# A trunk step on eight cores: sixteen convolution taps on TensorE and fifteen on VectorE, part of the work on GpSimd, and attention heads mixed in pairs

## The diff under test

- Convolution: TensorE takes 16 taps (4 packs of 4), VectorE 15, these on the 358 main columns alone. The 48 context columns of the 15 taps go to GpSimd: one multiplication of 15 x 48, four additions that halve it, and one of the bias.
- The low half of the layer's input tokens (`input_low`, 376 columns for each chunk) moves from VectorE to GpSimd. The DMA of these tokens is issued later, behind the first shifted copies.
- Heads are mixed in pairs, with the outputs transposed from the start (`o_part`), so that the later transposition (`turn_outputs`) is gone. The softmax denominators are spread over the partitions by two small matmuls for each pair.
- Between the layers 3 + 10 filler matmuls in place of 6 + 14; the first unit of layer 1 takes its products with `y_hi` ahead of those with `y_lo`.
- The order of the last projection units, and the slots of the cache copies: the last four are issued only once the last four weight units have been rounded.

```diff
-FILL = (6, 14)
+FILL = (3, 10)
-PACKS = 5
+PACKS = 4
+CTX_STEPS = 6
-COPY_AT = {n: 1 + (n >= 12) for n in range(4, U_Z0)} | ...
+COPY_AT = {n: 1 + (n == 9 or n >= 12) for n in range(4, U_Z0)} | ...
-COPY1_AT = {1, 5, 9, 55, 57, 59, 61, 70, 73, 76, 77, 78, 79, 80, 81, 83}
+COPY1_AT = {1, 3, 5, 55, 57, 59, 62, 66, 71, 74, 77}
+OUT_TICK = {2 * j + 3: j for j in range(KC)}
+GATES = ((0, 1), (2, 3), (4, 5), (6,), (7,))
...
 # sync
+                if n == 4:
+                    sp.dma_start(res[:, :, :], d["xy"]).then_inc(xy_in, 16)
                 load_unit(n + LAND)
-                if n == 1:
-                    sp.dma_start(res[:, :, :], d["xy"]).then_inc(xy_in, 16)
...
-            copy_next(len(COPIES))
+            for left in range(3, -1, -1):
+                sp.wait_ge(hi_done, UNITS - left)
+                copy_next(1)
...
 # tensor, project(r)
+                    if r == 0:
+                        pe.wait_ge(y_hi_done, k + 1)
+                        at = slice(c * HALF, (c + 1) * HALF)
+                        for x, w in ((y_hi, w_hi), (y_hi, w_lo), (y_lo, w_hi)):
+                            if x is y_lo:
+                                pe.wait_ge(y_lo_done, k + 1)
+                            for (a, size), out in zip(rows(b), outs):
+                                mm = pe.matmul(out[0:size, :], x[:, k, a:a + size], w[:, n % RING, at],
+                                               start=k == 0 and x is y_hi and w is w_hi, stop=False)
+                        continue
...
 # tensor, turn_probs(h)
+                if h % 2:
+                    pe.wait_ge(share_done, h // 2 + 1)
+                    for par in range(2):
+                        mm = pe.matmul(B[6][par * HD:(par + 1) * HD, SHARE_COLS],
+                                       share[0:NOWN, h - 1 + par:h + par].to_broadcast([NOWN, HD]),
+                                       ident[0:NOWN, 0:NOWN], start=True, stop=True)
...
 # tensor, mix(j)
                 for at, (g, col, n) in enumerate(PT_CHUNKS):
-                    v = v12[:, g - 1, cols] if g else v0[0:n, at, cols]
-                    mm = pe.matmul(o_cols(h), probsT[0:n, h % 2, at, :], v, start=at == 0, stop=at == NPT - 1)
+                    for par in range(2):
+                        h = 2 * j + par
+                        cols = slice(h * HD, (h + 1) * HD)
+                        v = v12[:, g - 1, cols] if g else v0[0:n, at, cols]
+                        mm = pe.matmul(o_cols(j)[par * HD:(par + 1) * HD, :], v, probsT[0:n, par, at, :],
+                                       start=at == 0, stop=at == NPT - 1)
...
 # tensor, the end
             project_out(4)
-            turn_outputs(3)
             project_out(5)
-            project_out(6)
-            project_out(7)
+            project_out(6, (0,))
+            project_out(7, (0,))
+            project_out(6, (1,))
+            project_out(7, (1,))
...
 # gpsimd
+            def context_taps(j):
+                if j >= 2:
+                    pool.wait_ge(conv_done, j - 1)
+                if j == 0:
+                    pool.wait_ge(vec_in, 16)
+                pool.wait_ge(u_done, 2 * j + 2)
+                row = u_in[:, j, CTX0 + PE_TAPS:NU]
+                x = bass.AP(row.tensor, row.offset, [list(row.ap[0]), [1, DVE_TAPS], [CLASSES, NCTX]])
+                ...
+                pool.tensor_tensor(prod[:, 0:DVE_TAPS, :], x, vec[:, j, PE_TAPS:W].unsqueeze(2).to_broadcast([P, DVE_TAPS, NCTX]),
+                                   ALU.mult).then_inc(ctx_tap, 1)
+                add(prod[:, 0:7, :], prod[:, 0:7, :], prod[:, 8:15, :])
+                add(prod[:, 0:4, :], prod[:, 0:4, :], prod[:, 4:8, :])
+                add(prod[:, 0:2, :], prod[:, 0:2, :], prod[:, 2:4, :])
+                add(prod[:, 0, :], prod[:, 0, :], prod[:, 1, :])
+                add(acc[:, j % 2, NM:NM + NCTX], prod[:, 0, :], vec[:, j, V_DWB:V_DWB + 1].to_broadcast([P, NCTX]))
+            def input_low(k):
+                pool.wait_ge(xy_hi_done, k + 1)
+                pool.tensor_tensor(y_lo[:, k, LIVE], res[:, k, LIVE], y_hi[:, k, LIVE].bitcast(F32), ALU.subtract)\
+                    .then_inc(xy_lo_done, 1)
+            for j in range(KC):
+                context_taps(j)
+                input_low(j)
...
 # vector, taps(j)
-                    for part, (at, size, x0, step) in enumerate(((0, NM, M0, 1), (NM, NCTX, CTX0, CLASSES))):
-                        ...
-                        dve.wait_ge(tap, 2 * (j * DVE_TAPS + i - 1) + part + 1)
-                        dve.scalar_tensor_tensor(out=a, in0=x, scalar=scale, in1=a, op0=ALU.mult, op1=ALU.add).then_inc(tap, 1)
+                    x, a = u_in[:, j, M0 + w:M0 + w + NM], acc[:, j % 2, 0:NM]
+                    ...
+                    dve.wait_ge(tap, j * DVE_TAPS + i)
+                    dve.scalar_tensor_tensor(out=a, in0=x, scalar=scale, in1=a, op0=ALU.mult, op1=ALU.add).then_inc(tap, 1)
```

More of the change, by code:

```diff
@@ L183 @@
 COPY_RUNS = 64
-COPY_AT = {n: 1 + (n >= 12) for n in range(4, U_Z0)} | {n: 1 for n in range(U_Z0, U_OUT0)} \
+COPY_AT = {n: 1 + (n == 9 or n >= 12) for n in range(4, U_Z0)} | {n: 1 for n in range(U_Z0, U_OUT0)} \
     | {n: n % 2 for n in range(U_OUT0, U_L1)}
-COPY1_AT = {1, 5, 9, 55, 57, 59, 61, 70, 73, 76, 77, 78, 79, 80, 81, 83}
+COPY1_AT = {1, 3, 5, 55, 57, 59, 62, 66, 71, 74, 77}
 YTURN_AT = {2: 0, 3: 1}
@@ L237, in build @@
             ident_rep = sb("ident_rep_sb", [P, IB], where=lay0)
-            spare = sb("spare", [P, 256], where=lay0)
+            prod = sb("prod", [P, DVE_TAPS, NCTX], where=lay0)
             x_hi = sb("x_hi", [P, KC, NX], F32R, lay0)
@@ L278, in build @@
             mask_p = sb("mask_p_sb", [P, NS], where=lay1)
-            o_tok = sb("o_tok", [P, D], where=lay1)
+            o_part = sb("o_part", [P, KC, NOWN], where=lay1)
+            share_T = sb("share_T", [P, 2, NOWN], where=lay1)
             y_tok = sb("y_tok", [P, D], where=lay1)
@@ L329, in build @@
         tap = sem("tap")
+        ctx_tap = sem("ctx_tap")
         bands_done = sem("bands_done")
@@ L356, in build @@
         res_done = sem("res_done")
+        y_hi_done = sem("y_hi_done")
         y_done = sem("y_done")
@@ L388, in build @@
         o_out = sem("o_out")
-        ot_done = sem("ot_done")
+        weighted = sem("weighted")
         mid_done = sem("mid_done")
@@ L467, in build, with o_cols @@
         PAIRS = KC // 2
-        def o_cols(h):
-            return B[2][0:NOWN, h % 4 * HD:(h % 4 + 1) * HD]
+        def o_cols(j):
+            return B[2][:, j % 2 * NOWN:(j % 2 + 1) * NOWN]
         tick_slot = {i: r for r, i in HEAD_AT.items()}
@@ L477, in keys_taken @@
             return max(i + 1 for s, i in STRIP.items() if s[0][0] == "k" and new_slot[i] < slot)
-        def ot_bank(u):
-            return B[7]
+        SHARE_COLS = slice(NPT * NOWN, (NPT + 1) * NOWN)
         users = [(r, 0, ("y", h), yt_out, h + 1) for r, h in YTURN_AT.items()]
@@ L487, in build @@
         users += [(r, 4, ("value", t), value_out, t + 1) for r, t in VALUE_AT.items()]
-        users += [(r, 5, ("out", u), mid_done, u + 1) for r, u in OT_AT.items()]
         users.sort(key=lambda x: x[:2])
@@ L495, in _ @@
             copies = iter(COPIES)
+            assert sum(COPY_AT.values()) + len(COPY1_AT) + 4 == len(COPIES)
             def copy_next(count):
@@ L988, in turn_probs, with mix @@
                                       ident[0:NOWN, 0:NOWN])
+                if h % 2:
[4 more added lines that the diff above has]
+                                       ident[0:NOWN, 0:NOWN], start=True, stop=True)
                 mm.then_inc(pt_done, 1)
-            def mix(h):
-                pe.wait_ge(pt_out, h + 1)
-                slot = tick_slot[h + 2]
+            def mix(j):
+                pe.wait_ge(pt_out, 2 * j + 2)
+                slot = tick_slot[2 * j + 3]
                 pe.wait_ge(ss_out, sum(x < slot for x in score_slot))
                 pe.wait_ge(new_out, keys_taken(slot))
[L997 to L1001, removed]
-                for at, (g, col, n) in enumerate(PT_CHUNKS):
-                    v = v12[:, g - 1, cols] if g else v0[0:n, at, cols]
-                    mm = pe.matmul(o_cols(h), probsT[0:n, h % 2, at, :], v, start=at == 0, stop=at == NPT - 1)
+                if j:
+                    pe.wait_ge(o_out, j)
+                if j % (KC // 2) == 0:
+                    pe.wait_ge(evac, STEP[("v2", j // 4)] + 1)
+                for at, (g, col, n) in enumerate(PT_CHUNKS):
+                    for par in range(2):
[4 more added lines that the diff above has]
+                                       start=at == 0, stop=at == NPT - 1)
                 mm.then_inc(av_done, 1)
@@ L1022, in gather_sample, with project_out @@
                 mm.then_inc(pick_done, 1)
[L1024 to L1033, removed]
+            def project_out(x, parts=(0, 1)):
                 n, (u, half) = U_OUT + x, divmod(x, 2)
-                if u % 2 == 0 and half == 0:
```

(103 more changed lines are left out.)

6 lines of the change are left out of this document (removed).

## What the kernel has to compute

```python
def conv_mixer(x, buf, w_in, dw_w, dw_b, ln_g, ln_b, w_out):      # layer 0
    h = jnp.einsum('btd,de->bte', x, w_in)                        # 1024 -> 3 x 1024
    a, gl, z = jnp.split(h, 3, axis=-1)
    u = a * jax.nn.sigmoid(gl)
    u_all = jnp.concatenate([buf.astype(u.dtype), u], axis=1)
    c = lax.conv_general_dilated(u_all, dw_w[:, None, :], ..., feature_group_count=E_CONV)   # depthwise, 31 taps
    c = layer_norm(c + dw_b, ln_g, ln_b)
    y = jax.nn.silu(c) * jax.nn.silu(z)
    return jnp.einsum('bte,ed->btd', y, w_out), u_all[:, -(CONV_WIDTH - 1):]

def dilated_attn_mixer(x, kv_bufs, p0, w_in, w_out):              # layer 1
    h = jnp.einsum('btd,de->bte', x, w_in)                        # q, k, v of three dilated groups, and z
    ...                                                           # 16 heads of 64; windows (128,1), (512,4), (2048,16)
    o = jnp.einsum('btgh,btghe->bthe', wgt.astype(o.dtype), o).reshape(B, T, E_ATTN)
    return jnp.einsum('bte,ed->btd', o * jax.nn.silu(z), w_out), new_kv

x = layer_norm(ALPHA * x + mixer(x), norm_g[i], norm_b[i])        # after each layer
```

## The kernel as it stood

| quantity | value |
| --- | --- |
| time, median of 3 runs | 495.2 us (493.44 to 496.54) |
| time of the profiled execution | 495.94 us |
| its span, slowest core | 494.2 us (cores 486.3 to 494.2) |
| granted TensorE clock, by core | 0.984 to 0.991 |
| TensorE busy | 469.5 us (95%) |
| VectorE busy | 363.1 us (73%) |
| ScalarE busy | 201.6 us (41%) |
| GpSimd busy | 2.7 us (1%), 12 instructions |
| DMA | 121.60 MB, mean 246 GB/s, 84.8% of 16 engines' span |
| chain that ended last | TensorE 69%, DMA 14%, VectorE 8% |

### One profiled run, no edit

One profiled execution on the slowest core, in us unless ns is written; L12 is line 12 of the kernel. 1 busy time (PEld: TensorE's weight loads), 2 busy tenths in 40 slices (PEclk: granted clock), 3 DMA queues, 4 the chain that ended last, 5 costly groups with the idle time before them and its releaser, 6 DMA issues.

```text
span 494.2 us, 9199 instructions; the slowest of 8 cores (486.3 to 494.2 us)
## 1 busy us (share of the span) xinstructions
PE 469.5 (95%) x3647; PEld 369.4 (75%) x3647; DVE 363.1 (73%) x715; ACT 201.6 (41%) x274; POOL 2.7 (1%) x12
## 2 busy tenths in 40 slices
PE   7989999999999989999999889999999999999973
PEld 7989888988889989987776558865568766656752
DVE  2699878999887878879556886565665566667855
ACT  4752022211326664447335464353542433333451
POOL 0000000000000000001000000000000000000000
PEclk9999999999999999989999999999999999999996
DMA  8999866888876799856998999999979699989981
GB/s 196 310 347 256 244 185 197 215 275 201 286 228 168 226 240 250 246 175 191 246 251 240 263 317 291 300 321 299 297 230 279 197 268 323 307 234 268 212 197 67
DMA packets 35118, 121.60 MB, mean 246 GB/s; under 512 B 6772, under 2 KB 9460, under 8 KB 32708
## 3 DMA queue, kind: packets, MB, share of 16 engines
q1 hardware_dynamic: 35076, 121.02, 84.8%
HBM read 106.20 MB, written 27.34 MB: 270 GB/s over the span
## 4 chain that ended last, share of the span: by engine, by line
PE 69%; DMA 14%; DVE 8%; issue 3%; ACT 2%; SPq 2%; DVEq 0%; ACTq 0%
PE pair L678 35%; PE pair L686 14%; DMA landing<-w_units 10%; PE pair L702 7%; PE pair L868 3%; DVE w_lo L1285 3%; DMA tiles<-v_pieces 2%; DMA u_rep<-u_in 2%; PE pair L976 1%; ACT w_hi L1106 1%; PE pair L921 1%; PE pair L1004 1%; SPq L520 1%; DVE res L1399 1%; PE pair L939 1%
## 5 line engine op out<-in xcount | busy, mean ns | idle before, releaser
L1285 DVE TENSOR_TENSOR w_lo<-landing,w_hi 128x1024 fp32r<-128x1024 f32 (+1 forms) x122 | 145.8, 1202 | 29.7 <-ACT w_hi L1106 22.8
L1106 ACT ACTIVATE w_hi<-landing 128x1024 fp32r<-128x1024 f32 x118 | 123.8, 1055 | 103.7 <-PE pair L678 56.9
L678 PE MATMUL pair<-w_hi,y_hi 128*128 128x512 f32 (+2 forms) x176 | 73.7, 419 | 2.7 <-DVE w_lo L1285 2.7
L678 PE MATMUL pair<-w_lo,y_hi 128*128 128x512 f32 (+2 forms) x176 | 69.4, 394 | 0.0
L678 PE MATMUL pair<-w_hi,y_lo 128*128 128x512 f32 (+2 forms) x176 | 69.3, 394 | 0.0
L1349 DVE SCALAR_TENSOR_TENSOR acc<-u_in,vec_sb,acc 128x358 f32<-128x358 f32 (+1 forms) x160 | 57.4, 444 | 0.0
L686 PE MATMUL pair<-x_hi,w_hi 128*128 128x260 f32 x256 | 53.2, 289 | 2.3 <-DVE w_lo L1285 1.8
L686 PE MATMUL pair<-x_lo,w_hi 128*128 128x260 f32 x256 | 52.1, 286 | 0.0
L686 PE MATMUL pair<-x_hi,w_lo 128*128 128x260 f32 x256 | 52.0, 285 | 0.0
L678 PEld LDWEIGHTS pair<-w_hi,y_hi 128*128 128x128 f32 (+2 forms) x176 | 30.2, 171 | 22.1 <-issue 7.8
L686 PEld LDWEIGHTS pair<-x_hi,w_hi 128*128 128x128 f32 x256 | 40.0, 191 | 3.7 <-DVE w_lo L1285 2.0
(11 more groups left out here) (198 smaller groups left out, 661.4 us busy)
## 6 DMA issues: line engine op xcount, KB each, us to landing
landing<-w_units SPq DMA_DIRECT2D x118, 512.0 KB, 7.3
kept<-cache SPq DMA_DIRECT2D x36, 480.0 KB, 7.2
u_rep<-u_in SPq DMA_DIRECT2D x32, 283.0 KB, 6.1
tiles<-k_pieces SPq DMA_DIRECT2D x6, 1024.0 KB, 10.4
tiles<-v_pieces SPq DMA_DIRECT2D x6, 1024.0 KB, 9.1
kept<-cache SPq DMA_DIRECT2D x8, 504.0 KB, 16.4
u_in<-xu SPq DMA_DIRECT2D x8, 290.0 KB, 8.7
res<-xy SPq DMA_DIRECT2D x1, 1536.0 KB, 13.0
```

The costliest lines, as they stand in the source:

```text
L678: mm = pe.matmul(out, *ops, start=first and q == 0, stop=last and q == 2)
L1106: act.activation(w_hi[:, n % RING, :], land(n), ACT.Copy).then_inc(hi_done, 1)
L1285: return dve.tensor_tensor(out, x, hi_.bitcast(F32), ALU.subtract)
```

## A guess before measuring

TensorE was taken to set the pace in the convolution stage, VectorE close behind. The sum was 495.2 - 6.4 (taps) - 4 (end) - 2 (filler, layer 1 start, band load) = 482.8; VectorE's tightness made it 485 us, range 476 to 509.

## Measured

New time over old: 1.0525, so slower.

| quantity | before | after |
| --- | --- | --- |
| time, median of 7 runs | 496.54 us (493.29 to 511.19) | 531.97 us (520.26 to 548.65) |
| ratio to before | | 1.0525, 95% interval 1.0457 to 1.0594 |
| time of the profiled execution | 495.94 us | 531.97 us |
| span of the slowest core in it | 494.2 us | 529.9 us |
| VectorE busy | 363.1 us | 389.2 us |

The change makes the kernel 5% slower. In part of the executions of both kernels some cores are granted a lower TensorE clock than the others (a mean of 0.81 to 0.93 in place of 0.95 to 1.00); the ratio leaves these executions out (without them the kernel after took 520.26 and 522.46 us), and the profile after is therefore read on core 1, which had 0.965 and a span of 515.2 us.

What follows compares the result with a forecast made beforehand.

Steps and rivals of the forecast that it cites:

- VectorE's load: Convolution stage: 15 wide taps at 589 ns, 8.8 us, less ten updates of 300 ns and a subtraction; near 15 us a chunk.
- The shorter taps on TensorE: Convolution stage: four packs in place of five take a fifth off 4.03 us, 0.8 us a chunk, 6.4 us in all.
- The rival: Convolution stage: GpSimd's reads hold VectorE up, 2.9 us a chunk, chunks of 18.4 us, end near 510 us; chance of slower 0.26.
- Gains of 7 us: Whole kernel: the other gains, 7 us, taken off the 22 us that VectorE's standing still would add.
- The end of the kernel: Last weight tiles: TensorE's 3.6 us wait for the low halves mostly goes, with some of the 0.64 clock; 4 us.
- the shorter filler and the new start of layer 1: Between the layers: fewer filler matmuls and layer 1 starting with the high halves give about 1 us.
- The earlier first band load: Start of the convolution stage: loading the first band earlier gives 1 us.

## Afterwards

### Why the prediction was wrong

It forecast 485 us with a range of 476 to 509 and chances of 0.62 for faster; the kernel became 5.25% slower (4.6% to 5.9%), and without the lowered clock it took 520.3 and 522.5 us.

**The main cause is that GpSimd's reads from SBUF hold VectorE up, in the stage where VectorE has no time to spare.** While GpSimd multiplies and adds context columns, VectorE's first tap takes some 1.88 us in place of 0.46 in six or seven of the eight chunks on every core, and in the chunk that was looked at three more taps are long by 0.2 to 0.8 us: 3.0 us together there, 2.7 us a chunk on average. With GpSimd's multiplication, additions and subtractions replaced by memsets of the same outputs, which read nothing, none of 112 wide taps exceeded 595 ns (1433 in the changed kernel) and the kernel took 499.3 us. The memsets are also shorter, so this run takes part of GpSimd's duration away with its reads. With all of GpSimd's work given back to VectorE, and the token load early again, it took 503.0 us. The changed kernel's executions with an undisturbed clock took 520.3 and 522.5 us. Work moved off VectorE to GpSimd thus cost more than it saved. GpSimd is held up too: its multiplication took 1.74 us once while VectorE stood idle, and 2.58 us when it began under a VectorE subtraction:

```profile
42.60 1.74 POOL L1311 TENSOR_TENSOR prod<-u_in,vec_sb 128x720 f32<-128x720 f32 x1
```

The Trainium skill (SBUF — State Buffer, "Who interferes with whom") says that VectorE and GpSimd share a port pair, and that an instruction of VectorE with two SBUF inputs contends with a GpSimd instruction that reads SBUF, not with one that only writes. The traces agree: 1433 ns at most with reads, 595 without. The same page of the Trainium skill says that a `tensor_scalar` can run in a mode that takes the shared pair; this case's first tap is one, and it was the one held up longest, though no run here shows in which mode it ran.

**VectorE's load was to stay near 15 us a chunk.** This is the step that failed. Measured were 18.1 to 19.2 us between the products of the later chunks. The prediction counted 15 taps at 589 ns, 8.8 us, against ten updates saved. But before, wide and narrow updates alternated, and a pair followed the next after 0.72 us, so the narrow ones cost 0.1 to 0.2 us each and not 0.3. A chain of wide taps alone, each needing the one before, goes at 0.63 us a step: 9.3 us, 1.5 us more than the 7.8 us of before. GpSimd's 2.7 to 3.0 us come on top. The shorter taps on TensorE were real: 3.34 us a chunk in place of 4.03, though 0.7 us and not the 0.8 forecast, and worth nothing while VectorE sets the pace. With 16 and 15 taps and GpSimd idle the kernel took 503.0 us, with 20 and 11 taps 496.8 us.

**The rival was named; that its size per chunk fitted was in part luck.** The way to a slower end that the prediction gave was VectorE standing still for GpSimd, 2.9 us a chunk; 2.7 to 3.0 us were measured. But the 2.9 us were GpSimd's elements at VectorE's pace, with VectorE standing still for all of it. GpSimd took 7.0 us for that work, and VectorE lost less than half of that; nor did the rival's 18.4 us a chunk count the 1.5 us of the longer chain. It had a chance of 0.26 and ended near 510 us, 10 us short of the measured 520.3 and 522.5, for two reasons. Gains of 7 us were set against it (6 in the prediction's own sum) that didn't exist. And the order of GpSimd's work was not read: the last low half of the tokens, which z on TensorE needs, stands behind the last chunk's context taps, and TensorE waited 9.7 us for it. With that half made first the ratio fell from 1.0525 to 1.0424, 5 us; the other part of the wait came back ahead of the last chunk's taps. VectorE was said to be busy 15.57 of 16 us; over 62 to 136 us it was 66.3 of 74 us. With so little room, added load on VectorE deserved more than a chance of 0.26.

**The end of the kernel was to gain 4 us.** The term was mis-sized: the wait of 3.6 us for the low halves was read on the slowest core alone, and the same wait was 1.0 us on six of the other seven cores. It did go (0.4 us on each core). But with the convolution put back in full and the rest of the change kept, the kernel took 496.8 us, ratio 1.0065 (1.0040 to 1.0090): no gain, a small loss. New in that kernel's waits are 2.0 to 4.3 us on each core for value tiles, whose queue also carries the moved cache copies. The 1 us counted for the shorter filler and the new start of layer 1 did not show in that sum either.

**The earlier first band load was to give 1 us.** This term had the wrong sign. The first taps on TensorE did start 1 to 2 us earlier, at 33.0 to 35.4 us against 35.9 to 36.6 (34.4 to 35.8 with the token load put back alone). But the price was the later load of the layer's input tokens, behind which the third chunk's products came at 57.0 to 60.1 us (before, 51.8 to 53.8; with the token load put back alone, 55.2 to 57.2). With the token load put back alone, z started at a median of 155.2 us in place of 158.5: the late load costs 3 us. With the memsets and the early token load together z started at 133.1 us, 3 us ahead of the kernel before (136.0). So with no reads by GpSimd the shorter taps on TensorE bring some of the 6.4 us forecast for them: 3 us.

**Left open.** Moving the token load back to its old place gave 537.1 us in all, with a granted clock of 0.81 between 260 and 380 us on all eight cores of the profiled execution. Whether the edit has a part in that isn't known. That the value tiles come late because of the moved cache copies, and where the 4 us behind the start of z go in detail, wasn't isolated.

### What to carry to other kernels

Before work is moved to an idle GpSimd, look at what VectorE does at the same moment: where VectorE has little time to spare (here 66 of 74 us busy before the change) and its instructions read two tensors from SBUF, the help can cost more than it saves: GpSimd's 7 us of work a chunk cost VectorE about 3 us. A load that is moved back to let another go first has users of its own: look when they need it. A helper engine works in order, so put first what the critical engine needs next. Read a wait at the end on all cores before it is priced.

### What the runs showed of the hardware

- VectorE's `tensor_scalar` of 358 columns took 464 ns alone and 1.88 us beside GpSimd's multiplication, ending 0.2 us after it; memsets on GpSimd stretched none of 112 taps by more than 3 ns over the median of 592.
- A chain of dependent 358-column updates on VectorE goes at 0.63 us a step; alternating with independent 48-column updates, 0.72 us for both.
- TensorE's granted clock can be 0.81 for over 100 us well after the stage that a kernel's edit touches (260 to 380 us, TensorE busy 118.5 to 119.4 of 120 us). What brings it on was not found.
- After TensorE had stood still from before 150 us to 158.5 us, its granted clock was 0.51 (the lower level, 1.2 GHz) from 158 to 162 us and 1.00 from 162 us on: 12 matmuls in the first 4 us, 25 in the next.
